# The page transfers of three sample sequences are issued by GpSimd instead of SyncE

## What was changed

For sequences 3, 5 and 7 SyncE skips the pages. GpSimd, after its last `memset` and ahead of its work for the prompt attention, waits for the same outputs, reads the same page numbers and issues the same transfers, and signals them by a semaphore of their own. TensorE waits on that semaphore for these sequences.

```diff
+BY_POOL = (3, 5, 7)
...
-    _at[_sem] += 16 * (PAGES if _src.endswith("pages") else 1)
+    _at[_sem] += 16 * (0 if (_src, _row) in [("sel_pages", b) for b in BY_POOL] else PAGES if _src.endswith("pages") else 1)
...
             for i, (src, row) in enumerate(BLOCKS):
+                if src == "sel_pages" and row in BY_POOL:
+                    continue
...
             nc.gpsimd.memset(qbd, 0.0).then_inc(qbd_zero, 1)
+            pool.wait_ge(pages_in, 16)
+            for b in BY_POOL:
+                pool.wait_ge(o_mm, b - 2)
+                lo, _ = PLACE[B_OF["sel_pages", b]]
+                for j in range(PAGES):
+                    page = pool.value_load(pages[0:1, b * PAGES + j:b * PAGES + j + 1], min_val=0, max_val=POOL - 1)
+                    pool.dma_start(ring[:, lo + j * 512:lo + (j + 1) * 512],
+                                   ext["sel_pages"][bass.ds(page, 1), :, :].rearrange("o p n -> (o p) n")).then_inc(sel_by_pool, 16)
...
             def block_there(i):
+                if BLOCKS[i][0] == "sel_pages" and BLOCKS[i][1] in BY_POOL:
+                    pe.wait_ge(sel_by_pool, 16 * PAGES * (BY_POOL.index(BLOCKS[i][1]) + 1))
+                    return
                 pe.wait_ge(block_in[PLACE[i][1]], LOADED[i])
```

More of the change, by code:

```diff
@@ L377, in program @@
         pages_in = sem("pages_in")
+        sel_by_pool = sem("sel_by_pool")
         pairs_in = sem("pairs_in")
```

## What the kernel has to compute

```python
past_cmp = cache_cmp_l[page_table].reshape(B, past_len, 2, N_KV, HEAD_DIM)
past_sel = cache_sel_l[page_table].reshape(B, past_len, 2, N_KV, HEAD_DIM)
...
kcc = compress(full_cmp[:, :, 0], cmp_pe[0], cmp_w1[0], cmp_w2[0])
ksb = to_sel_blocks(full_sel[:, :, 0])
vsb = to_sel_blocks(full_sel[:, :, 1])
win_all = jnp.concatenate([cache_win_l.astype(h.dtype), new_win], axis=1)
...
o = gates[..., 0:1] * o_cmp + gates[..., 1:2] * o_sel + gates[..., 2:3] * o_win
```

## Baseline

| what | value |
|---|---|
| time, median of 3 runs | 1946.41 us (1944.63 to 1947.43) |
| the profiled execution's own time | 1946.72 us |
| its span | 1944.9 us, granted TensorE clock 0.959 |
| PE, DVE, ACT, POOL busy | 92%, 37%, 33%, 31% |
| sample attention, from its first scores to the prompt attention | 1119.0 to 1222 us |
| SyncE's instruction for a transfer of a selected page, x64, median | 0.338 us |
| PE idle ahead of L872 (scores), ended by DMA `attn_t<-in_win`, 1080 to 1225 us | 21.5 us, 3 times, longest 7.4 us |
| selected pages from issue to landing, median | 3.1 us |
| DMA engines busy, 1133.6 to 1159.3 us | 0.79, at 242 GB/s |

### One profiled run, no edit

One profiled execution on the slowest core, in us unless ns is written; L12 is line 12 of the kernel. 1 busy time (PEld: TensorE's weight loads), 2 busy tenths in 40 slices (PEclk: granted clock), 3 DMA queues, 4 the chain that ended last, 5 costly groups with the idle time before them and its releaser, 6 DMA issues.

```text
span 1944.9 us, 31391 instructions
## 1 busy us (share of the span) xinstructions
PE 1792.0 (92%) x13401; PEld 1620.3 (83%) x13401; DVE 727.1 (37%) x1117; ACT 646.1 (33%) x1045; POOL 595.1 (31%) x284
## 2 busy tenths in 40 slices
PE   5999689999999999899899876899889999999998
PEld 5974579999999979899788633556779999999978
DVE  5979543021212245243000543677443021212242
ACT  4243643232222233322111133577443231322331
POOL 4653122333333313232200000455422333333312
PEclk9999789999999999899899788899989999999999
DMA  6253031332221212123544555100211222222211
GB/s 210 87 59 30 25 127 66 130 130 109 87 87 66 87 66 87 65 78 115 161 130 130 166 175 181 45 2 1 78 66 65 81 73 87 87 87 75 79 64 71
DMA packets 60411, 175.89 MB, mean 90 GB/s; under 512 B 22754, under 2 KB 23666, under 8 KB 46642
## 3 DMA queue, kind: packets, MB, share of 16 engines
q1 hardware_dynamic: 59602, 172.98, 27.8%
q10 hardware_dynamic: 128, 0.88, 0.3%
q0 software_dynamic: 544, 0.03, 0.0%
HBM read 163.88 MB, written 15.41 MB: 92 GB/s over the span
## 4 chain that ended last, share of the span: by engine, by line
PE 81%; DVE 9%; ACT 3%; DMA 2%; SPq 1%; POOL 1%; issue 1%; ACTq 0%; DVEq 0%; POOLq 0%
PE ps L604 20%; PE ps L606 20%; PE ps L605 20%; PE ps L816 6%; PE ps L953 3%; PE ps L964 2%; PE ps L981 2%; DVE ps L1489 2%; PE ps L645 2%; POOL w_lo L530 1%; DMA attn_t<-in_win 1%; PE ps L872 1%; ACT w_hi L1019 1%; DVE hb L1376 1%; PE ps L766 1%
## 5 line engine op out<-in xcount | busy, mean ns | idle before, releaser
L530 POOL TENSOR_TENSOR w_lo<-w_raw,w_hi 128x2048 fp32r<-128x2048 f32 x98 | 452.9, 4622 | 879.6 <-ACT w_hi L1019 879.6
L604 PE MATMUL ps<-ha,w_hi 128*128 128x288 f32 x1920 | 576.1, 300 | 35.4 <-DVE hb L1376 17.2
L605 PE MATMUL ps<-hb,w_hi 128*128 128x288 f32 x1920 | 573.4, 299 | 0.0
L606 PE MATMUL ps<-ha,w_lo 128*128 128x288 f32 x1920 | 573.1, 298 | 0.0
L604 PEld LDWEIGHTS ps<-ha,w_hi 128*128 128x128 f32 x1920 | 367.8, 192 | 40.1 <-issue 23.3
L605 PEld LDWEIGHTS ps<-hb,w_hi 128*128 128x128 f32 x1920 | 368.2, 192 | 0.0
L606 PEld LDWEIGHTS ps<-ha,w_lo 128*128 128x128 f32 x1920 | 367.9, 192 | 0.0
L604 PE MATMUL ps<-hid_hi,w_hi 128*128 128x288 f32 x1024 | 301.8, 295 | 0.0
L606 PE MATMUL ps<-hid_hi,w_lo 128*128 128x288 f32 x1024 | 301.7, 295 | 0.0
L605 PE MATMUL ps<-hid_lo,w_hi 128*128 128x288 f32 x1024 | 301.7, 295 | 0.0
L1019 ACT ACTIVATE w_hi<-w_raw 128x2048 fp32r<-128x2048 f32 x98 | 186.9, 1907 | 171.0 <-PE ps L606 165.1
(11 more groups left out here) (243 smaller groups left out, 2014.6 us busy)
## 6 DMA issues: line engine op xcount, KB each, us to landing
w_raw<-in_w SPq DMA_DIRECT2D x98, 1024.0 KB, 4.7
ring<-in_cmp_pages SPq DMA_DIRECT2D x64, 256.0 KB, 2.9
ring<-in_sel_pages SPq DMA_DIRECT2D x64, 256.0 KB, 3.1
attn_t<-in_win SPq DMA_DIRECT2D x16, 512.0 KB, 5.8
x<-in_x SPq DMA_DIRECT2D x4, 576.0 KB, 5.7
out_y<-x SPq DMA_DIRECT2D x8, 288.0 KB, 2.1
w_raw<-in_ple SPq DMA_DIRECT2D x2, 1024.0 KB, 4.7
w<-in_w SPq DMA_DIRECT2D x1, 2048.0 KB, 7.7
```

Of the source, the lines that this page charges most:

```text
L530: nc.gpsimd.tensor_tensor(w_lo[j % 2][:, :], w_raw[:, k, :], w_hi[j % 2][:, :].bitcast(F32), ALU.subtract).then_inc(w_ready, 1)
L604: nc.tensor.matmul(to, wh, chunk(hi, k, a * HT, HT), start=k == 0, stop=False)
L605: nc.tensor.matmul(to, wh, chunk(lo, k, a * HT, HT), start=False, stop=False)
L606: return nc.tensor.matmul(to, wl, chunk(hi, k, a * HT, HT), start=False, stop=k == C - 1)
```

## Forecast, written ahead of the run

The prediction took one loop in the sample attention as the bound: 0.8 to start, 13.6 for pages and 4.5 to land make 18.9 us, 3 us later three times, 9 in all, giving 1955.5 us, range 1943 to 1974.

## Measured

About level: a run takes 0.31% less time than it did.

The changed kernel took 1939.91 us (median of 16 runs, 1936.65 to 1944.4) against 1946.28 us before (16 runs, 1944.63 to 1950.68). The ratio is 0.9969, with a 95% interval of 0.996 to 0.9978: faster by 0.3%, 4.3 to 7.8 us. The forecast was 1955.5 us.

The account below looks back on a forecast made before the run.

Parts of the forecast that it names:

- The bottleneck: Sample attention, 1117 to 1222 us: bound by one loop, SyncE issuing eight pages in 8.57 us before two window transfers.
- the loop: From the end of outputs 0 to the scores of sequence 3: 15.5 us before the change.
- the three waits: TensorE idle before the scores of sequences 3, 5 and 7, 7.42 us at sequence 3, 21.5 us in all.
- GpSimd's pace: Issuing pages on GpSimd: 0.7 us to read the number plus 0.6 to 1.3 for the transfer, likeliest 1.7 a page.
- the low end of the estimate: GpSimd's cost per page, estimated at 1.3 to 2 us: the low end is 1.3 us.
- the forecast 18.9: Length in us of the loop for sequences 3, 5 and 7 after the change, in place of 15.5 to 16.2.
- The landing and the start: In the changed loop: 0.8 us to start before GpSimd's eight pages and about 4.5 us to land after them.
- The even sequences: Pages still on SyncE: pages 4 start some 2 us earlier; their 16 us loop binds only if GpSimd is fast.
- The strongest other side: GpSimd pages cost about what SyncE's do and land in 3 us: up to 11 us sooner, 1935.5 us; faster 0.17.

## Afterwards

### Why the prediction was wrong

**The main cause.** The kernel became 0.3% faster because, for sequences 3, 5 and 7, the two 512 KB window transfers no longer queue behind eight page issues. Before, SyncE issued eight pages in 8.6 us and only then the windows, and a window took another 5.6 us to land; TensorE waited for the windows for 21.5 us in all. From the outputs that free the place in the ring to the scores that need the new pages this loop took 16.2 us on average in two traces; with the windows issued by SyncE at once and the pages by GpSimd beside them it took 14.7 in three traces. Three times 1.56 us is the 4.7 us by which the sample attention shortened. That it is the queueing, and not the second engine, was shown from both sides: with everything left on SyncE and only the windows put ahead of the pages the kernel took 1938.3 us, no slower than the changed kernel (1940.6 beside it, 1946.8 before), and with pages and windows both on GpSimd in the old order it took 1954.1 us.

**The bottleneck: right.** The prediction found the loop, the three waits and their size, and that the window transfers would leave early. They were issued by 1137.4 us, 1.9 us after the outputs of sequence 0, and a page, no longer a window, ended each of the three waits.

**GpSimd's pace: wrong, and this turned the sign.** The prediction took 1.7 us a page: 0.7 to read the page number and 0.6 to 1.3 for a transfer over 128 partitions, added. Measured were 1.15 us. The instruction took 0.55 us for 256 KB in 128 rows, just what the earlier ones took for 0.8 KB (0.56), and the gap between two of them 0.60 us. Even the low end of the estimate, 1.3, was too high: nothing in the trace of the kernel before showed that the larger transfer would take longer, the 1.3 us least of all, and the reading was charged to GpSimd at more than its gap. Eight pages at 0.55 us too much are 4.4 us; 18.9 less 4.4 is 14.5, and the loops measured 14.7. With the pace put to 1.69 us by a second reading of each page number, the loops became 18.0 us against the forecast 18.9, and the kernel took 1952.5 us, 5.7 us slower than before (0.23%), where the forecast had 9 us: the sign goes with the pace. The Trainium skill, DMA: Bandwidth & Descriptors, section Anatomy of one DMA, calls descriptor generation small, with many descriptors to be had before its cost shows; by that rule, the trace agrees: 0.55 and 0.56 us for two transfers of very different size.

**The landing and the start: off, and the errors cancelled.** The prediction gave 0.8 us to start; it was 1.24 to 1.65, 1.4 on average. It counted eight pages where seven intervals lie between the first issue and the last: at the measured pace, 9.2 us in place of 8.2. It gave 4.5 us to land; from the issue of the last page to the scores it was 4.1 to 5.9, 5.1 on average. The measured sum is 1.4 + 8.2 + 5.1 = 14.7. That the prediction's own terms with the right pace give nearly the same, 14.5, is luck.

**The even sequences: right as far as it went.** Pages 4 did start 2.3 us earlier (0.8 us after outputs 1 in place of 3.1), and the scores of sequence 4 followed outputs 2 at once. Those of sequence 6 still waited, 1.03 us, but the scores of 7 behind them waited 6.04 us for a page, so the even sequences did not bind.

**The strongest other side: its condition was nearly met, and it did not follow.** It had the kernel 11 us faster if a page costs GpSimd what it costs SyncE and lands in 3 us. The pace was that of SyncE (starts 1.15 against 1.10 us apart), the landing was not (median 4.4 us). But the condition would not have been enough. The prediction's own 0.8 to start, 8.6 for eight pages and 3 to land are 12.4 us after the outputs of sequence 0, and TensorE was free 8.1 us after them. With the windows put ahead of the pages on SyncE, the last page of sequence 3 did land in 3.2 us, and its scores still waited 5.05 us.

**The issuer in itself.** The Trainium skill, DMA: Bandwidth & Descriptors, section Issuing engine by pattern, says that transfers issued from the sync and scalar engines are generally faster than GpSimd's. In the issuing the traces agree: SyncE starts a page every 1.10 us against 1.15, and its first page leaves 0.77 us after the outputs that free the place, against 1.24 to 1.65. In the landing they do not agree throughout: SyncE's pages took 3.5 us against GpSimd's 4.4 in the first trace of the changed kernel, but 4.1 against 3.4 with the windows behind the pages on GpSimd. The change won in spite of its engine, not by it.

**What stays open.** The median over all runs fell by 6.4 us and the traces show 4.7. The interval allows it, but the three traces of the changed kernel range from 95.4 to 98.7 us in the sample attention, and a loop of the same code (sequence 5) took 13.7 us once and 15.0 us another time. Start and issuing were the same in these, 9.6 us; it is the last page, which took 4.1 us once and 5.4 us the other time to reach TensorE. Why it did was not isolated.

### What to carry to other kernels

Where a wait needs several transfers from one queue, look at which one lands last and how long it stood behind others, and try another order before another engine: put the large, slow-landing transfer ahead of the many small issues. To move issues to GpSimd, price a page by a measured interval between two issues with its register reads in it, not by adding up parts; its 1.15 us instead of 1.7 decided the sign here. A second issuing engine was not needed here: the order alone gave 1938.3 us, the second engine 1940.6, and the second engine with the windows last 1954.1. All this is from one kernel; in another, what stands last in a queue has to be read from its own trace.

### What the runs showed of the hardware

- The duration of GpSimd's transfer instruction was the same for 0.8 KB and for 256 KB (0.56 and 0.55 us); for a 512 KB window it was 0.71 to 0.73 us. Whether bytes or the number of rows decide was not separated.
- A second read of a page number cost GpSimd 0.54 to 0.58 us a page (1.69 to 1.73, less 1.15).
- An idle wait has a second price. Before, TensorE stood still from 1142.1 to 1149.4 us, and the eight score matmuls behind it took 3.68 us, at half the granted clock (1.2 GHz), where the eight of sequence 4, after an idle time of 1.41 us, take 1.94 us at full clock (2.4 GHz). By stretch, with the granted clock ahead of the last two columns (us; PE, PEld, DVE, ACT, POOL busy; clock, DMA share, GB/s):

```profile
1142.10:1149.40 7.30, 0.00 (x0) 0.01 (x1) 1.15 (x4) 0.00 (x0) 0.00 (x0) 0.80 0.86 297
1149.40:1153.10 3.70, 3.67 (x10) 1.34 (x12) 0.00 (x0) 0.00 (x0) 0.00 (x0) 0.50 0.94 301
...
1161.00:1163.00 2.00, 2.00 (x10) 0.87 (x12) 0.00 (x0) 0.00 (x0) 0.00 (x0) 1.00 0.71 152
```

The change shortened the waits but kept all three, and with them this price: 3.68 us again at 1150.66, and for sequences 5 and 7. With the windows ahead on SyncE the scores of sequence 7 had no wait ahead of them and took 1.94 us, though those of sequence 6 then took 3.42.
